# Moving the stages of a software pipeline, and shifting a side job's work towards it

## The chip, the cores and the metric

The kernel runs on one core of one Trainium2 chip. The metric is the device time of one execution, in microseconds (us).

## The reference

One transformer block follows another on 512 tokens of width 1024. The part that matters here is the end of the first block and the whole of the second one:

```python
# first block, last sublayer: every token picks 8 heads x 16 experts
act = jax.nn.gelu(jnp.einsum('td,tkd->tk', xt, peer_u[it]), approximate=False)
y = jnp.einsum('tk,tkd->td', gt * act, peer_v[it])
...
# second block
h = rms_norm(x, norm1_g) * (1 + sc1) + sh1
proj = h @ w_in                       # then gated linear attention and dilated attention
x = x + g1 * (mixed @ w_out)
h = rms_norm(x, norm2_g) * (1 + sc2) + sh2
u = causal_depthwise_conv(h @ w_up, conv_w, conv_b)     # width 3, 2 x 2816 channels
u_gate, u_val = jnp.split(u, 2, axis=-1)
x = x + g2 * ((jax.nn.silu(u_gate) * u_val) @ w_down)
```

All arithmetic is float32. The kernel gets there by splitting each factor of a product into a rounded high part and a remainder, and adding three products.

## The kernel before, in words

**The side job (Gather).** Each of 512 pairs (4 token tiles x 128 picks) is one *step*. GpSimd issues an indirect DMA (L2230) that brings 128 rows of 8 KB, 1.05 MB, into a slot of a ring of 9. VectorE forms 128 dot products (L2243), ScalarE applies GELU and the gate and spreads the result on a diagonal (L2264, L2266, L2271), TensorE multiplies the diagonal with the second half of the rows (L2282 for the first 256 steps; L2302, two steps at a time, after that). A step's slot comes free when its product is done. The first 259 steps run by themselves. The rest run beside the second block's work on its first two token tiles: each phase of that work has a number of *units*, and `side(count, units)` spreads `count` steps evenly over them. At the end of a unit VectorE, ScalarE and TensorE each do that unit's steps, in program order with the unit's own work. ScalarE waits for VectorE's dot product, so it can't start the next unit's work before that. What is left at the end runs by itself (`finish_gather`).

**Order of the whole.** First block; 259 steps alone; then for token tiles 0 and 1, with steps beside it, `second_front` (norm, input projection, `gla`, attention, output projection) and `second_ffn`; the remaining steps; then for tiles 2 and 3, with no side job, `second_front` and `second_ffn` again. Names that begin with m20 and f0 are the first pass, m22 and f2 the second.

**The feed-forward loop (`ffn_half`).** There are NF = 22 chunks of 128 channels. A chunk has 4 units v = 4c .. 4c+3 of the up-projection. Per unit, ScalarE rounds 128 x 512 weights (L2843, "high cut"), VectorE makes the remainder (L2903), TensorE does 12 matmuls of 256 columns (L2878 to L2880). Then per chunk: ScalarE scales the result and adds the bias (IDENT, L2859), VectorE adds the other two taps of the convolution (TAPS, L2916 to L2920), ScalarE does SILU (L2864), VectorE multiplies (MULT, L2927), ScalarE and VectorE split the down weights and the product (SPLIT, L2850 to L2852 and L2907, L2909), and TensorE does 12 matmuls of 512 columns (DOWN, L2889 to L2891). All engines run the same loop over v; a constant says at how many units behind the chunk's first one each of these is placed in the order. Within one v, TensorE does the unit, then DOWN, then the side steps; ScalarE the high cut, SPLIT, IDENT, SILU, side; VectorE the remainder, SPLIT, TAPS, MULT, side.

Three waits tie the engines together. The rounded down weights `wcut` have one buffer, so SPLIT of chunk c waits on ScalarE until DOWN of chunk c-1 is finished (`downed`). Raw weights come through a ring, which SyncE refills in this order:

```python
for v in ENDS:
    if RAW <= v < UNITS:
        sp.wait_ge(lo_made, v - RAW + 1)
        load(v)
    c = chunk(v, SPLIT + 1)
    if c is not None and c + RD < NF:
        sp.wait_ge(w_lo, c + 1)       # VectorE has made the remainder of the down weights (L2907)
        load_down(c + RD)
```

and TensorE waits for the remainder of each unit (`lo_made`) and, at DOWN, for `a_lo` and `w_lo`. The first pass has rings of 6 raw and 1 down buffers and 5 cut buffers; the second 12, 3 and 8. `Ahead(d, raw, down, E, ED)` says how many of them are loaded during the norm phase before the loop, whose end waits for those loads.

Of the kernel before, what the change touches and what calls it, by code (L numbers as in the profile page):

```python
# [25 lines left out]
KD = D // P  # L26
# [14 lines left out]
DIL_H, DIL_E = 8, 64  # L41
DFF = 2816
NF = DFF // P
# [905 lines left out]
def project_loads(jobs):  # L949

    wd = jobs[0][0]
    return lambda raw: [(raw[:, k, 0:wd.shape[1]], wd[k * P:(k + 1) * P, :]) for k in range(raw.shape[1])]
# [139 lines left out]
def out_loads(w_dram):  # L1092

    return lambda raw: [(raw[:, r, :], w_dram[r * P:(r + 1) * P, :]) for r in range(2)]
# [1680 lines left out]
def ffn_half(nc, name, consts, resid, d, kept, group, hs, cut, ring, u, conv, before, side=ALONE, out_dram=None):  # L2775
# [7 lines left out]
    raw, down, E, ED = ring.raw, ring.down, ring.early, ring.early_down  # L2783
    RAW, CUT, RD = len(raw), len(cut), len(down)
    UP = 2 if side.BANKS else 4
    gate = kept.rows[:, 1, :]
    cw, cb = conv["cw"], conv["cb"]
    UNITS = 4 * NF
    IDENT, TAPS, SILU, MULT, SPLIT, DOWN = 8, 9, 10, 11, 13, 11
    with Phase(nc, name) as ph:  # L2790
        wcut = ph.line("wcut", [P, 2, D])
        acut = ph.line("acut", [P, 2, TOK])
# [7 lines left out]
        chunk = lambda v, lag: (v - lag) // 4 if (v - lag) % 4 == 0 and 0 <= (v - lag) // 4 < NF else None  # L2800
        up = lambda c: acc[:, c % UP, :].rearrange("p (g q) -> p g q", g=2)
        tap = lambda c, g, j: cw[:, c * 6 + g * 3 + j:c * 6 + g * 3 + j + 1]
        ENDS = range(UNITS + SPLIT)
        block = ph.straight()

        @block.sync
        def _(sp):
# [6 lines left out]
            def load_down(c):  # L2814
                sp.dma_start(down[c % RD], ring.lower(c)).then_inc(down_landed[c % RD], 16)  # L2815
# [3 lines left out]
            for c in range(ED, RD):  # L2819
                load_down(c)  # L2820
            for v in ENDS:
                if RAW <= v < UNITS:
# [13 lines left out]
        def _(act):  # L2836
            for v in ENDS:
                if v < UNITS:
# [29 lines left out]
        def _(pe):  # L2868
            for v in ENDS:
                if v < UNITS:  # L2870
# [28 lines left out]
        def _(dve):  # L2899
            for v in ENDS:  # L2900
                if v < UNITS:
# [38 lines left out]
def second_front(nc, consts, resid, mod, d, kept, group, space, inputs, pacer=None):  # L2940

    n = len(group)
    TOK = n * P
    cols = slice(group[0] * P, group[0] * P + TOK)
    seen = (group[-1] + 1) * P
    name = f"m2{group[0]}"
    part = lambda i: mod[:, i * KD:(i + 1) * KD]
    side = (lambda count, units: pacer.take(count, units)) if pacer is not None else (lambda count, units: ALONE)
    with Phase(nc, name) as ph:
        feature_major = lambda j: inputs[:, j * 4 * TOK:(j + 1) * 4 * TOK].rearrange("p (c q) -> p c q", q=TOK)  # L2950
        qT, qkT, grT = (feature_major(j) for j in range(3))
        gv = inputs[:, 12 * TOK:].rearrange("p (t e) -> p t e", t=n)
        head_gains = Tables(ph, g_q=([P, 1], d["q_norm_g"]), g_k=([P, 1], d["k_norm_g"]))
        aq, ak = space[:, :, 0:512], space[:, :, 512:]
        mixT = space.rearrange("p t n -> p (t n)").rearrange("p (k q) -> p k q", k=KD)
        with Phase(nc, name + "g") as ph2:
            gla_tables = Tables(ph2, wg=([GLA_RANK, 2, P], d["gla_w_gate"].rearrange("r (c p) -> r c p", p=P)), bg=([P, 2], d["gla_b_gate"]),
                                gn=([P, 1], d["gla_norm_g"]), mask=([P, P], d["c_gla_mask"]), keep=([P, TOK], d["c_scan_keep"][:, 0:TOK]))
            lowT = ph2.sb("lowT", [GLA_RANK, TOK])
            made = Decays(ph2, ph2, consts["ident"], gla_tables, lowT, qkT) if pacer is None else None  # L2960
            with Phase(nc, name + "h") as ph3:
                hs = ph3.line("hs", [P, 2, KD, TOK])
                ring = Early(ph3.sb("raw", [P, 5 if pacer is not None else KD, BANK], side="right"), project_loads([(d["w_in_2"][:, 3 * 512 + GLA_RANK:4 * 512 + GLA_RANK], None)]))
                norm_transpose(nc, name + "n", consts, resid, hs, d["norm1_g"], mod=(part(1), part(0)), tokens=group, early=[ring, head_gains] + ([gla_tables] if made is not None else []),
                               keep=space, side=side(10, n))
                tok = lambda dst: ("tok", [(P, i * P, dst(i)) for i in range(n)])
                feat = lambda fn, dst: ("feat", fn, [dst[:, j, :] for j in range(4)])
                c_att = 3 * 512 + GLA_RANK
                low = [(1536, GLA_RANK, ("feat", ACT.Copy, [lowT[:, :]]))]
                att = [(c_att, 512, tok(lambda i: aq[:, i, :])), (c_att + 512, 512, tok(lambda i: ak[:, i, :]))]  # L2970
                rest = [(c_att + 1024, 512, tok(lambda i: kept.av[:, group[i], :])), (0, 512, feat(ACT.Copy, qkT)),
                        (512, 512, tok(lambda i: gv[:, i, :])), (1024, 512, feat(ACT.Silu, grT))]
                order = att + rest + low if pacer is not None else att + low + rest
                jobs = [(d["w_in_2"][:, c:c + width], o) for c, width, o in order]
                with Phase(nc, name + "i") as ph4:
                    beside = side(68, len(jobs) * KD)
                    guest = HeadNorm(ph4, consts, aq, ak, (head_gains["g_q"], head_gains["g_k"]), qT, kept.kT[:, :, cols], n, beside)
                    if made is not None:
                        guest = Two(guest, made)
                    project(nc, name + "p", hs, jobs, ring, [gla_tables] if made is None else [], guest, tokens=TOK, side=beside)  # L2980
            gla(nc, name + "l", consts, qkT, gv, lowT, grT, gla_tables, mixT, kept.state, group, [], side(36, 7 + n), made)
        dilated = Tables(ph, table=([P, DIL_H, seen], d["c_dilated"][:, :, SEQ - seen:]))
        out_ring = Early(ph.sb("out_ring", [P, 2, D]), out_loads(d["w_out_2"]))
        at = lambda x: lambda h: x[64 * (h % 2):64 * (h % 2) + 64, h // 2, :]
        attention(nc, name + "a", consts, at(qT), at(kept.kT), kept.av, None, dilated, 0, DIL_E ** -0.5, mixT[:, 4:8, :], [out_ring],
                  tiles=group, slots=2 if pacer is not None else 4, side=side(40, DIL_H * n // 2 + 1))
        out_project(nc, name + "o", mixT, d["w_out_2"], KD, resid, out_ring, gate=kept.rows[:, 0, :], tiles=group, side=side(34, 2 * KD - 2))


def second_ffn(nc, consts, resid, mod, d, kept, out, group, pacer=None, space=None, lent=None):  # L2990

    name = f"f{group[0]}"
    hosted = pacer is not None
    part = lambda i: mod[:, i * KD:(i + 1) * KD]
    side = (lambda count, units: pacer.take(count, units)) if hosted else (lambda count, units: ALONE)
    with Phase(nc, name) as ph:
        hs = ph.line("hs", [P, 2, KD, len(group) * P])
        if hosted:
            cuts = ph.line("cut", [P, 5, 2, 4, P])
            down = [lent[:, 0:D]]  # L3000
            raw = [lent[:, D + 512 * r:D + 512 * r + 512].rearrange("p (k n) -> p k n", k=4) for r in (2, 3, 4, 5, 0, 1)]
            u = space.rearrange("p i (g q) -> p i g q", g=4)[:, :, 0:2, :]
        else:
            cuts = ph.line("cut", [P, 8, 2, 4, P])
            raws, downs = ph.sb("raw", [P, 12, 4, P]), ph.sb("down", [P, 3, D])
            down, raw = [downs[:, r] for r in range(3)], [raws[:, r] for r in range(12)]
            u = ph.sb("u", [P, 2, 2, len(group) * P])[:]
        cut = [cuts[:, r] for r in range(cuts.shape[1])]
        conv = Tables(ph, cw=([P, NF * 6], d["conv_w"].rearrange("p i g j -> p (i g j)")), cb=([P, NF * 2], d["conv_b"].rearrange("p i g -> p (i g)")))
        ring = Ahead(d, raw, down, 4, 0)  # L3010
        norm_transpose(nc, name + "n", consts, resid, hs, d["norm2_g"], mod=(part(4), part(3)), tokens=group, early=[conv, ring], keep=space, side=side(6, len(group)),
                       whole=lent[:, 0:2 * KD * P].rearrange("p (i k n) -> p i k n", i=2, k=KD) if hosted else None)
        ffn_half(nc, name + "m", consts, resid, d, kept, group, hs, cut, ring, u, conv, None if hosted else kept.before, side(56, 4 * NF + 13), None if hosted else out)


def program(nc, d, out, stop=9):
# [90 lines left out]
```

## Time and profile before

| | us |
|---|---|
| median of 3 runs (lowest, highest) | 2767.69 (2767.35, 2770.97) |
| the profiled execution, its own time | 2770.97 |
| its span, first to last instruction | 2769.1 |
| busy: TensorE matmul / VectorE / ScalarE / GpSimd | 2159.7 / 1688.3 / 1168.9 / 667.9 |
| mean DMA rate over the span | 259 GB/s |

No engine is busy all the time; matmuls are pipelined, so 78% of the span for TensorE is more than its real load. Times below are counted from the start of the span.

### The profile page before, as it was taken

The page shows a single profiled execution, that of the slowest core. Times are in us where ns is not written, and L with a number is a line of the kernel's source. Part 1 is how long each engine was busy: PE and PEld are TensorE (multiplying, and loading weights), DVE is VectorE, ACT ScalarE, POOL GpSimd, SP SyncE. Part 2 cuts the span into 40 slices and gives each one's busy share as a digit, 9 for nine tenths or more (in the row PEclk, how much of TensorE's full clock was granted, in tenths as well). Part 3 has the DMA queues.
Part 4 walks back from the last instruction along what each step waited for, and adds up shares of the span by engine and source line. Part 5 has one row for each costly group of instructions (what it writes and reads, how often), then busy time and mean ns, then how long its engine had stood idle before and what let it go on. Part 6 is the DMA issues. An engine that isn't in the chain of part 4 may idle for free. (4 is left out here: it accounts for less than half of the span.)

```text
span 2769.1 us, 30946 instructions
## 1 busy us (share of the span) xinstructions
PE 2159.7 (78%) x10330; PEld 1321.1 (48%) x10330; DVE 1688.3 (61%) x3745; ACT 1168.9 (42%) x2853; POOL 667.9 (24%) x612
## 2 busy tenths in 40 slices
PE   6999888979876878777577765775787876876987
PEld 6778755766332323222234311222565654746876
DVE  6673356446889888774555563654555555545666
ACT  3223355133433333333433453643556664534443
POOL 0210030003444544443333442442211110100000
PEclk9999988989999999999798976887898998978999
DMA  7663101224999999999897997997777673414443
GB/s 262 212 192 97 36 7 33 88 101 194 422 421 421 381 421 408 421 393 421 359 415 296 389 405 289 386 420 320 276 258 269 238 258 119 122 69 146 156 152 104
DMA packets 168783, 718.36 MB, mean 259 GB/s; under 512 B 23040, under 2 KB 39712, under 8 KB 102960
## 3 DMA queue, kind: packets, MB, share of 16 engines
q0 software_dynamic: 73728, 536.90, 47.9%
q1 hardware_dynamic: 94896, 179.47, 20.0%
q8 instruction: 84, 1.38, 0.2%
q14 instruction: 75, 0.61, 0.1%
HBM read 714.17 MB, written 2.10 MB: 259 GB/s over the span
## 5 line engine op out<-in xcount | busy, mean ns | idle before, releaser
L2230 POOL DMA_INDIRECT peer_w<-in_peer_uv,peer_eidx x510 | 570.5, 1119 | 1020.4 <-PE peer_Y L2302 614.5
L2282 PE MATMUL peer_Y<-peer_w,peer_diag 128*128 128x512 f32 x1016 | 500.1, 627 | 136.5 <-ACT peer_diag L2271 130.1
L2243 DVE CUSTOM_DVE_ANT_0 peer_w<-peer_w,peer_xtok 128x1024 f32<-128x1024 f32 x382 | 466.0, 1221 | 143.4 <-DMA peer_w<-in_peer_uv,peer_eidx 142.1
L2302 PE MATMUL peer_Y<-peer_w,peer_diag 64*64 64x512 f32 x2048 | 325.3, 710 | 121.2 <-ACT peer_diag L2271 94.3
L2264 ACT ACTIVATE peer_a<-peer_dots 128x1 f32<-128x1 f32 x512 | 103.6, 202 | 704.2 <-DVE peer_dots L2243 703.5
L2282 PEld LDWEIGHTS peer_Y<-peer_w,peer_diag 128*128 128x128 f32 x1016 | 181.8, 194 | 450.2 <-ACT peer_diag L2271 297.9
L2302 PEld LDWEIGHTS peer_Y<-peer_w,peer_diag 64*64 64x64 f32 x2048 | 59.6, 147 | 328.2 <-PE peer_Y L2302 147.4
L2243 DVE CUSTOM_DVE_ANT_0 peer_w<-peer_w,peer_xrot 128x1024 f32<-128x1024 f32 x128 | 156.1, 1219 | 17.9 <-DMA peer_w<-in_peer_uv,peer_eidx 13.7
L2266 ACT ACTIVATE peer_a<-peer_a,peer_gates 128x1 f32<-128x1 f32 x512 | 150.8, 294 | 16.6
L2903 DVE TENSOR_TENSOR f_cut<-peer_qT,f_cut 128x512 fp32r<-128x512 f32 x88 | 60.7, 691 | 136.5 <-ACT f_cut L2843 136.4
L1084 ACT ACTIVATE p_cut<-m1h_raw 128x512 fp32r<-128x512 f32 (+2 forms) x96 | 58.2, 609 | 198.0 <-PE p_acc L1031 115.5
L1058 DVE TENSOR_TENSOR p_cut<-m1h_raw,p_cut 128x512 fp32r<-128x512 f32 (+2 forms) x96 | 65.9, 689 | 99.3 <-ACT p_cut L1084 99.3
L2878 PE MATMUL f0m_acc<-f_hs,f_cut 128*128 128x256 f32 x352 | 104.3, 296 | 12.2 <-DVE f_cut L2903 9.8
L2878 PE MATMUL f2m_acc<-f_hs,f_cut 128*128 128x256 f32 x352 | 101.2, 287 | 8.6 <-DVE f_cut L2903 8.5
L2271 ACT ACTIVATE peer_diag<-all_ident,peer_a 128x128 f32<-128x128 f32 x256 | 102.7, 401 | 9.1 <-PE peer_Y L2282 0.8
L2903 DVE TENSOR_TENSOR f_cut<-f_raw,f_cut 128x512 fp32r<-128x512 f32 x88 | 60.3, 689 | 75.9 <-ACT f_cut L2843 75.5
L2271 ACT ACTIVATE peer_diag<-peer_halves,peer_a 128x64 f32<-128x64 f32 x256 | 89.1, 348 | 31.3 <-PE peer_Y L2302 23.4
L2879 PE MATMUL f0m_acc<-f_hs,f_cut 128*128 128x256 f32 x352 | 101.1, 287 | 0.0
L2880 PE MATMUL f0m_acc<-f_hs,f_cut 128*128 128x256 f32 x352 | 100.9, 287 | 0.0
L2879 PE MATMUL f2m_acc<-f_hs,f_cut 128*128 128x256 f32 x352 | 100.8, 286 | 0.0
L2880 PE MATMUL f2m_acc<-f_hs,f_cut 128*128 128x256 f32 x352 | 100.6, 286 | 0.0
L2889 PE MATMUL f0m_sums<-f0m_wcut,f0m_acut 128*128 128x512 f32 x88 | 45.6, 519 | 62.3 <-DVE f0m_acut L2909 62.3
(549 smaller groups left out, 4744.3 us busy)
## 6 DMA issues: line engine op xcount, KB each, us to landing
m_gates<-in_w_ada SPq DMA_DIRECT2D x48, 512.0 KB, 4.1
peer_qT<-in_w_up SPq DMA_DIRECT2D x88, 256.0 KB, 6.4
f_raw<-in_w_up SPq DMA_DIRECT2D x88, 256.0 KB, 5.2
m1h_raw<-in_w_in SPq DMA_DIRECT2D x80, 256.0 KB, 3.2
m20h_raw<-in_w_in SPq DMA_DIRECT2D x48, 256.0 KB, 7.3
m22h_raw<-in_w_in SPq DMA_DIRECT2D x48, 256.0 KB, 3.2
peer_qT<-in_w_down SPq DMA_DIRECT2D x22, 512.0 KB, 5.7
f_down<-in_w_down SPq DMA_DIRECT2D x22, 512.0 KB, 3.9
```

The source lines that it names most:

```text
L1058: dve.tensor_tensor(cut[:, u % CUT, 1, 0:n], raw[:, u % RAW, 0:n], cut[:, u % CUT, 0, 0:n].bitcast(F32), ALU.subtract).then_inc(lo_made, 1)
L2230: pool.indirect_dma_start(self.slot(n).rearrange("p c n -> p (c n)"), None, self.uv_dram, bass.IndirectOffsetOnAxis(self.col(self.eidx, n) ...
L2243: dve.tensor_tensor_reduce(u, u, x, 1.0, 0.0, ALU.mult, ALU.add, self.col(self.dots, n)).then_inc(self.dotted, 1)
L2264: act.activation(self.col(self.a, n), self.col(self.dots, n), ACT.Gelu).then_inc(self.gelued, 1)
L2266: act.activation(self.col(self.a, n), self.col(self.a, n), ACT.Copy, scale=self.col(self.gates, n)).then_inc(self.weighed, 1)
L2271: act.activation(self.stationary(n), mask[:], ACT.Copy, scale=self.col(self.a, n)).then_inc(self.spread, 1)
L2282: ins = pe.matmul(self.Y[:, h, :], self.stationary(n), self.slot(n)[:, 1, h * BANK:(h + 1) * BANK], start=(k == 0), stop=(k == PICKS - 1))
L2302: ins = pe.matmul(self.Y[out, h, :], self.stationary(n + j)[rows, :], self.slot(n + j)[rows, 1, h * BANK:(h + 1) * BANK], start=(k == 0 an ...
L2878: pe.matmul(up(c)[:, g, :], hi[:, j, :], hs[:, 0, k, :], start=(k == 0), stop=False)
L2879: pe.matmul(up(c)[:, g, :], hi[:, j, :], hs[:, 1, k, :], start=False, stop=False)
L2880: ins = pe.matmul(up(c)[:, g, :], lo[:, j, :], hs[:, 0, k, :], start=False, stop=(k == KD - 1))
L2903: dve.tensor_tensor(cut[v % CUT][:, 1], raw[v % RAW], cut[v % CUT][:, 0].bitcast(F32), ALU.subtract).then_inc(lo_made, 1)
```

## The change

It moves the stages of the feed-forward loop in the order of v (each of the first five three units earlier, DOWN one later, so that DOWN now stands two units behind SPLIT and not two ahead), takes 34 side steps out of the first pass of `second_front`, puts 32 more beside the first pass of the feed-forward loop, and loads 12 raw and 3 down buffers ahead in the second pass, instead of 4 and none. The steps left for the end go from 6 to 8.

```diff
@@ ffn_half
-    IDENT, TAPS, SILU, MULT, SPLIT, DOWN = 8, 9, 10, 11, 13, 11
+    IDENT, TAPS, SILU, MULT, SPLIT, DOWN = 5, 6, 7, 8, 10, 12
...
-        ENDS = range(UNITS + SPLIT)
+        ENDS = range(UNITS + DOWN)
@@ second_front
-                               keep=space, side=side(10, n))
+                               keep=space, side=side(8, n))
...
-                    beside = side(68, len(jobs) * KD)
+                    beside = side(56, len(jobs) * KD)
...
-            gla(..., group, [], side(36, 7 + n), made)
+            gla(..., group, [], side(30, 7 + n), made)
...
-                  ..., side=side(40, DIL_H * n // 2 + 1))
+                  ..., side=side(32, DIL_H * n // 2 + 1))
-        out_project(..., side=side(34, 2 * KD - 2))
+        out_project(..., side=side(28, 2 * KD - 2))
@@ second_ffn
-        ring = Ahead(d, raw, down, 4, 0)
+        ring = Ahead(d, raw, down, 4 if hosted else 12, 0 if hosted else 3)
...
-        ffn_half(..., side(56, 4 * NF + 13), ...)
+        ffn_half(..., side(88, 4 * NF + 12), ...)
```

## Rows read from the trace of the kernel before

**Rows 1.** Windows by stage: start:end, length, engines busy, granted clock, DMA share, GB/s.

```profile
1362.00:1590.00 228.00, 170.38 (x984) 82.14 (x978) 123.06 (x212) 93.02 (x279) 81.02 (x74) 0.92 0.94 371
1590.00:1913.00 323.00, 210.79 (x1192) 65.03 (x1192) 176.04 (x348) 152.57 (x444) 122.07 (x114) 0.80 0.94 382
1948.00:2305.00 357.00, 280.76 (x1760) 207.86 (x1760) 208.33 (x384) 208.44 (x410) 57.31 (x53) 0.90 0.72 257
2528.00:2769.00 241.00, 203.36 (x1320) 185.29 (x1320) 152.12 (x338) 107.76 (x197) 0.00 (x0) 0.95 0.46 148
```

**Rows 2.** Waits in the first feed-forward loop, 1948 to 2305: total us, times, longest.

```profile
PE f0m_sums L2889 <- DVE f0m_acut L2909: 62.3, 20, 6.4
```

**Rows 3.** Waits in the second feed-forward loop, 2528 to 2769.

```profile
ACT f_cut L2843 <- DMA f_raw<-in_w_up: 50.9, 31, 4.2
PE f2m_sums L2889 <- DVE f2m_acut L2909: 32.1, 18, 2.8
...
ACT f2m_wcut L2850 <- PE f2m_sums L2891: 2.3, 2, 1.8
```

**Rows 4.** The chain that ended last, 2528 to 2769: shares, then two pieces (start, us).

```profile
by line: DMA f_raw<-in_w_up 41.6%; DVE f2m_wcut L2907 10.8%; issue 9.4%; ACT f2m_wcut L2850 8.4%; ACT f_cut L2843 4.9%; ACT f_u L2859 3.7%; PE f2m_sums L2889 2.9%; SPq L2812 2.7%; PE f2m_sums L2891 2.3%; PE f2m_sums L2890 2.3%; SPq L2815 2.
...
2547.90 1.24 DVE f2m_wcut L2907
...
2703.90 1.24 DVE f2m_wcut L2907
```

**Rows 5.** Timeline of one chunk's period in the second loop: start, us, engine, line.

```profile
2620.22 1.23 DVE L2907 TENSOR_TENSOR f2m_wcut<-f_down,f2m_wcut 128x1024 fp32r<-128x1024 f32 x1 [0.25 <-ACT f2m_wcut L2850]
...
2621.47 0.33 SPq L2815 DMA_DIRECT2D f_down<-in_w_down  x1
...
2621.94 0.39 PE L2889 MATMUL f2m_sums<-f2m_wcut,f2m_acut 128*128 128x512 f32 x1
...
2624.71 0.28 PE L2878 MATMUL f2m_acc<-f_hs,f_cut 128*128 128x256 f32 x1
...
2626.65 0.63 ACT L2843 ACTIVATE f_cut<-f_raw 128x512 fp32r<-128x512 f32 x1 [2.21 <-DMA f_raw<-in_w_up]
...
2627.32 0.69 DVE L2903 TENSOR_TENSOR f_cut<-f_raw,f_cut 128x512 fp32r<-128x512 f32 x1 [2.73 <-ACT f_cut L2843]
...
2629.93 1.05 ACT L2850 ACTIVATE f2m_wcut<-f_down 128x1024 fp32r<-128x1024 f32 x1
...
2631.01 1.23 DVE L2907 TENSOR_TENSOR f2m_wcut<-f_down,f2m_wcut 128x1024 fp32r<-128x1024 f32 x1 [0.26 <-ACT f2m_wcut L2850]
...
2632.62 0.67 PE L2889 MATMUL f2m_sums<-f2m_wcut,f2m_acut 128*128 128x512 f32 x1 [2.00 <-DVE f2m_acut L2909]
...
2633.09 0.63 PE L2890 MATMUL f2m_sums<-f2m_wcut,f2m_acut 128*128 128x512 f32 x1
```

**Rows 6.** Timeline of ScalarE's high cuts in the input projection, first pass.

```profile
1407.84 0.61 ACT L1084 ACTIVATE m20p_cut<-m20h_raw 128x512 fp32r<-128x512 f32 x1
...
1411.17 0.61 ACT L1084 ACTIVATE m20p_cut<-m20h_raw 128x512 fp32r<-128x512 f32 x1
...
1415.65 0.62 ACT L1084 ACTIVATE m20p_cut<-m20h_raw 128x512 fp32r<-128x512 f32 x1
```

**Rows 7.** Timeline of ScalarE's high cuts in the first feed-forward loop.

```profile
2168.14 0.63 ACT L2843 ACTIVATE f_cut<-peer_qT 128x512 fp32r<-128x512 f32 x1 [0.17 <-DMA peer_qT<-in_w_up]
...
2169.57 0.62 ACT L2843 ACTIVATE f_cut<-peer_qT 128x512 fp32r<-128x512 f32 x1
...
2176.48 0.61 ACT L2843 ACTIVATE f_cut<-peer_qT 128x512 fp32r<-128x512 f32 x1
...
2182.40 0.61 ACT L2843 ACTIVATE f_cut<-peer_qT 128x512 fp32r<-128x512 f32 x1
...
2185.72 0.62 ACT L2843 ACTIVATE f_cut<-peer_qT 128x512 fp32r<-128x512 f32 x1
...
2187.50 0.61 ACT L2843 ACTIVATE f_cut<-peer_qT 128x512 fp32r<-128x512 f32 x1
```

More of the change, by code:

```diff
@@ L2980, in second_front @@
                     project(nc, name + "p", hs, jobs, ring, [gla_tables] if made is None else [], guest, tokens=TOK, side=beside)
-            gla(nc, name + "l", consts, qkT, gv, lowT, grT, gla_tables, mixT, kept.state, group, [], side(36, 7 + n), made)
+            gla(nc, name + "l", consts, qkT, gv, lowT, grT, gla_tables, mixT, kept.state, group, [], side(30, 7 + n), made)
         dilated = Tables(ph, table=([P, DIL_H, seen], d["c_dilated"][:, :, SEQ - seen:]))
@@ L2985, in second_front @@
         attention(nc, name + "a", consts, at(qT), at(kept.kT), kept.av, None, dilated, 0, DIL_E ** -0.5, mixT[:, 4:8, :], [out_ring],
-                  tiles=group, slots=2 if pacer is not None else 4, side=side(40, DIL_H * n // 2 + 1))
-        out_project(nc, name + "o", mixT, d["w_out_2"], KD, resid, out_ring, gate=kept.rows[:, 0, :], tiles=group, side=side(34, 2 * KD - 2))
+                  tiles=group, slots=2 if pacer is not None else 4, side=side(32, DIL_H * n // 2 + 1))
+        out_project(nc, name + "o", mixT, d["w_out_2"], KD, resid, out_ring, gate=kept.rows[:, 0, :], tiles=group, side=side(28, 2 * KD - 2))
 def second_ffn(nc, consts, resid, mod, d, kept, out, group, pacer=None, space=None, lent=None):
@@ L3009, in second_ffn @@
         conv = Tables(ph, cw=([P, NF * 6], d["conv_w"].rearrange("p i g j -> p (i g j)")), cb=([P, NF * 2], d["conv_b"].rearrange("p i g -> p (i g)")))
-        ring = Ahead(d, raw, down, 4, 0)
+        ring = Ahead(d, raw, down, 4 if hosted else 12, 0 if hosted else 3)
         norm_transpose(nc, name + "n", consts, resid, hs, d["norm2_g"], mod=(part(4), part(3)), tokens=group, early=[conv, ring], keep=space, side=side(6, len(group)),
                        whole=lent[:, 0:2 * KD * P].rearrange("p (i k n) -> p i k n", i=2, k=KD) if hosted else None)
-        ffn_half(nc, name + "m", consts, resid, d, kept, group, hs, cut, ring, u, conv, None if hosted else kept.before, side(56, 4 * NF + 13), None if hosted else out)
+        ffn_half(nc, name + "m", consts, resid, d, kept, group, hs, cut, ring, u, conv, None if hosted else kept.before, side(88, 4 * NF + 12), None if hosted else out)
 def program(nc, d, out, stop=9):
```

## The prediction, made before the changed kernel was run

> **What bounds the kernel now.** I read the windows by stage first, to have a length for each stage that the change touches: the input projection 228 us, the rest of the front (gla, attention, output projection) 323 us, the first feed-forward loop 357 us, the second 241 us [rows 1]. Then the waits of the two loops. They invite a wrong reading: TensorE stands still at L2889 for 62.3 us in the first loop and 32.1 us in the second, because DOWN comes ahead of the SPLIT that feeds it [rows 2, 3], and the change puts DOWN behind SPLIT. But an idle engine only costs something if it is on the path. The chain that ended last answers that: in the second loop it runs through the DMA of the up weights (41.6%), L2907 and L2850, and hardly through matmuls [rows 4]. The timeline of one chunk shows why. When VectorE has made the remainder of the down weights (2620.22 + 1.23 = 2621.45), SyncE is released, issues the down load (2621.47) and only then the next four up loads. The first lands so late that ScalarE cuts it at 2626.65, after waiting for the DMA; two more cuts and the next L2850 (2629.93) follow, and the next L2907 ends at 2632.24 [rows 5]. So the loop is a circle: L2907, load, cut, cut, cut, L2850, L2907. It takes 10.8 us here and on average (2703.90 - 2547.90) / 15 = 10.4 us [rows 4]. The ring of 12 buffers doesn't help, as SyncE stands at its wait for `w_lo` whatever is free. TensorE fits inside.
>
> In the front and in the first loop I look at the distance between ScalarE's high cuts, because ScalarE waits in each unit for VectorE's dot product. In the projection a unit with one side step lasts 1411.17 - 1407.84 = 3.33 us, one with two 1415.65 - 1411.17 = 4.48 us [rows 6]. In the first loop units without a step last 1.43 us (2168.14 to 2169.57) or 1.78 us (2185.72 to 2187.50), those with one 3.32 us (2182.40 to 2185.72), or 6.91 us (2169.57 to 2176.48) where SPLIT and TAPS are in the unit too [rows 7].
>
> **The change part by part.**
>
> *Fewer steps in the front.* Of the 34 steps taken away, 12 are in the projection, where 68 steps on 56 units become 56: each was the second of its unit and cost 4.48 - 3.33 = 1.15 us, together -14. The other 22 (norm 2, gla 6, attention 8, output projection 6) stand several to a unit. Their price is bounded by 1.15 us, a further dot product behind another, and by the time per step of the stages they are in, 323 us for 36 + 40 + 34 = 110 steps, 2.94 us, with the DMA engines at 0.94 [rows 1]. I take 1.9, near the middle, as both the transfers and the chain are nearly full: -42. Together -56, between -39 and -79.
>
> *More steps in the first feed-forward loop.* 56 steps on 101 units become 88 on 100. Nearly every added step makes a unit without one into one with one, so the price isn't 1.15 but the difference of the two kinds of unit: 3.32 - 1.43 = 1.9 us, and 6.91 - 1.78 = 5.1 us in the unit with SPLIT and TAPS [rows 7]. Part of the latter is hidden today: the longer the unit, the shorter the wait for the load that was issued in it. Lower bound 1.15, the bare second step of the projection; upper bound 3.5, the mean of 1.9 and 5.1. I take 2.5, since most units don't hold SPLIT but some of the 5.1 is real: 32 x 2.5 = +80, between +37 and +112. That TensorE no longer waits 62.3 us for L2909 I cost at nothing: ScalarE and VectorE need 16 us and more per chunk (357 / 22) and hide it. Without that cover it would be a gain of up to 62.
>
> *The two more steps at the end* cost 1.15 to 2.94 us each: +3.
>
> *The moved stages, second feed-forward loop.* Against each other IDENT to SPLIT keep their distances, and the loads still wait for the same L2907: that part of the circle doesn't change. What changes is DOWN. It stood at v = 4c+11, long done when ScalarE came to the next L2850, at 4c+17 (2.3 us of waiting in the whole stage [rows 3]). Now DOWN of chunk c stands at 4c+12, behind unit 4c+12, and that unit's weights are the first of the four loads that SyncE issues only after L2907 of chunk c (at 4c+10). And L2850 of chunk c+1, at 4c+14, waits for `downed`, since `wcut` has one buffer. So TensorE's unit and DOWN enter the circle: L2907, load, cut, remainder, unit, DOWN, L2850, L2907. Behind the waiting L2850 stand on ScalarE the split of the product and all cuts; behind the next L2907 on VectorE stands SyncE. Worked out from the end of L2907 at 2621.45 [rows 5]: 5.20 us to the cut (2626.65), 1.36 to the end of the remainder (2627.32 + 0.69), 12 matmuls of the unit, 4 units being 2624.71 to (2632.62 - 2.00), 5.91, so 1.48; DOWN 2624.71 - 2621.94 = 2.77 and 0.2 for the drain of its last one; 1.05 + 0.03 for L2850, 1.23 for L2907. Sum 13.3 us, against 10.4.
>
> On top of this comes the clock. After its wait of 2.00 us at 2632.62 TensorE starts its 512-column matmuls 0.47 us apart (2633.09 - 2632.62), against 2.77 / 12 = 0.23 when it had been busy before: that is the 1.2 GHz level against 2.4 [rows 5]. In the new circle TensorE works 4 x 1.48 + 2.77 = 8.7 of 13.3 us and idles 4.6, just before the unit and DOWN. Full clock gives 13.3; half clock for all of unit and DOWN gives 13.3 + 1.5 + 2.8 = 17.6. The granted clock of the whole stage is 0.95 though it holds 18 such waits [rows 1, 3], so the lower level comes after some of them only; with longer waits I take a third of the 4.3 us, 1.4, and 14.7. The Trainium skill (TensorE: Matmul & The Clock Gate, section Loop structure matters more than you think) says that a loop nest with a long DMA wait ahead of its matmuls runs them at the lower clock; by that rule it would be 17.6 in every chunk. The row at 2632.62 agrees with it.
>
> Loads come with 19 of the 21 circles, so 19 x 14.7 = 279. Today it is 18 x 10.4 = 187 and, for the last, about 8, together 195 (at full clock 19 x 13.3 = 253, at half 334). The two remaining circles lose their wait and shorten to about 5.6 (DOWN, L2850, L2907: 2.8 + 1.1 + 1.2, and 0.5 for handing over), an estimate, for -3. So +81, between +55 and +136. In the first loop the same circle exists, but there 88 steps already keep ScalarE at some 18 us a chunk, above it; it is in the +80.
>
> *More loads ahead of the second loop.* 12 raw and 3 down buffers, 4.7 MB, must land before the norm phase ends; at the 371 to 382 GB/s of rows 1 that is 13 us, so the norm phase may end a few us later, and the first units of the loop start without their waits: longest wait for an up load 4.2 us [rows 3]. I cost the two at nothing together, -5 to +5.
>
> Sum: -56 + 80 + 3 + 81 = +108 on the profiled execution's 2771.0, 2879. Its time is 3.3 us above the median of the runs, so I predict 2876.
>
> **The rivals.** *A, faster: TensorE's stall at L2889 is the bound.* Place: `a_lo` in both loops. Then 62.3 + 32.1 us go [rows 2, 3], the front gives 56, the 32 steps cost only TensorE's share, say 1.1 us each, +35, and 3 at the end: -113, 2655. It decides if the load's landing follows TensorE and not L2907. For it speaks the size of the waits; against it the chain, which passes through the load [rows 4]. *B, the circle of the second loop stays 10.4*, because DOWN is hidden after all: -56 + 80 + 3 = +27, 2795. Against it: the order in the code and 13.3 from rows. *C, half clock for unit and DOWN in every circle*: +27 + 136, 2931. For it the 0.47 us [rows 5]; against it that the granted clock over the whole loop is still 0.95, with such waits in 18 of its chunks [rows 1, 3]. This is the case that the page named above describes. *D, steps are cheap in the first loop and dear in the front:* -79 + 37 + 3 + 81 = +42, 2810.
>
> **How the numbers follow.** Forecast 0.50, C 0.17, D 0.13, B 0.12, A 0.08. The forecast's own range is 2835 to 2920. The range of 8 in 10 goes from B to beyond C: 2790 to 2945. A measurement of this kernel tells 0.2% (5.5 us) from no change. Slower has 0.50 + 0.17 + 0.13 + 0.12 less 0.02 for mixtures of B and D that end near zero: 0.90; same 0.02; faster 0.08.
>
> **What would show it.** In the second loop L2850 waits for L2891 some 19 times, about 2 to 5 us each, and L2907 comes every 13 to 18 us; the wait of L2889 for L2909 is gone. The front's windows shrink by 14 and 42 us. The first loop grows from 357 to about 437 us, with high cuts 3.3 us apart or more nearly everywhere. I am wrong if the second loop's L2907 still comes every 10.4 us, or if the first loop grows by less than 37 us.

## The result, and the profile after

| | before | after |
|---|---|---|
| median of 4 runs (lowest, highest), us | 2767.52 (2764.69, 2770.97) | 2849.57 (2843.55, 2861.61) |
| the profiled execution, its own time | 2770.97 | 2851.38 |
| its span | 2769.1 | 2849.6 |
| mean granted clock | 0.906 | 0.889 |

After takes 1.0302 times as long as before, with a 95% interval of 1.0266 to 1.0337. It is slower by 82 us, where 108 were forecast (2876 us).

First the span is cut at the first transpose or matmul of each stage. All stage lengths from here on, of the experiments too, are taken that way. They are somewhat longer than the windows of [rows 1], because the first loop here includes its tail and the steps left at the end.

| stage, us | before | after | difference | forecast |
|---|---|---|---|---|
| input projection | 224.2 | 206.2 | -18.0 | -14 |
| other front: norm, gla, attention, output projection, norm of the first loop | 387.3 | 344.9 | -42.4 | -42 |
| first feed-forward loop and the steps left | 372.9 | 438.1 | +65.2 | +83 |
| norm ahead of the second loop | 12.2 | 17.4 | +5.2 | 0 |
| second feed-forward loop | 240.9 | 310.5 | +69.6 | +81 |

The stages not in the table differ by under 2 us. The sum is +80 for the two profiled executions. Each length comes from one profiled execution. Among the kernels below, stages whose code is the same differ by up to 5 us (the front of e2_counts 552.6, of e10_dec_wcut2 548.0), so smaller differences are not read as an effect unless they come back. The windows of after, one for each of [rows 1] and in their columns:

```profile
1364.00:1571.00 207.00, 155.43 (x875) 80.47 (x876) 108.92 (x188) 82.13 (x242) 64.50 (x60) 0.92 0.89 337
1571.00:1848.00 277.00, 185.22 (x1031) 60.42 (x1029) 149.53 (x306) 136.03 (x384) 102.30 (x94) 0.80 0.92 366
1888.00:2305.00 417.00, 329.40 (x1996) 221.21 (x2000) 242.54 (x443) 233.55 (x503) 92.06 (x85) 0.87 0.80 298
2539.00:2850.00 311.00, 230.64 (x1320) 207.24 (x1320) 151.55 (x338) 109.50 (x197) 0.00 (x0) 0.86 0.32 103
```

In the last window every engine has the same instructions as before (1320, 338, 197), and they need 70 us more. So nothing was added there: it is waiting. The waits of that window, total us, times, longest:

```profile
PE f2m_acc L2878 <- DVE f_cut L2903: 83.4, 38, 13.8
...
DVE f2m_wcut L2907 <- ACT f2m_wcut L2850: 80.5, 22, 6.9
ACT f2m_wcut L2850 <- PE f2m_sums L2891: 68.1, 21, 5.8
...
ACT f_cut L2843 <- DMA f_raw<-in_w_up: 46.9, 30, 2.6
...
PE f2m_sums L2889 <- DVE f2m_acut L2909: 5.6, 2, 2.8
```

The wait that the change aims at is gone: L2889 behind L2909 fell from 32.1 to 5.6 us. In its place ScalarE stands 68.1 us at L2850, behind the last matmul of DOWN; before it was 2.3 us [rows 3]. The wait for the loads is as long as it was (46.9 against 50.9). The chain that ended last now has DOWN's three lines and L2878 in it, which were nearly absent in [rows 4]:

```profile
by line: DMA f_raw<-in_w_up 27.2%; DVE f2m_wcut L2907 8.7%; ACT f2m_wcut L2850 7.5%; PE f2m_acc L2878 7.3%; PE f2m_sums L2889 7.2%; PE f2m_sums L2890 6.9%; PE f2m_sums L2891 6.7%; DVE f_cut L2903 5.1%; PE f2m_acc L2880 5.0%; PE f2m_acc L287
```

One period of the second loop in the timeline of after, the counterpart of [rows 5]:

```profile
2681.14 1.23 DVE L2907 TENSOR_TENSOR f2m_wcut<-f_down,f2m_wcut 128x1024 fp32r<-128x1024 f32 x1 [2.69 <-ACT f2m_wcut L2850]
...
2682.77 1.86 SPq L2812 DMA_DIRECT2D f_raw<-in_w_up  x4
...
2685.57 0.58 PE L2878 MATMUL f2m_acc<-f_hs,f_cut 128*128 128x256 f32 x1 [2.75 <-DVE f_cut L2903]
...
2688.01 1.30 ACT L2843 ACTIVATE f_cut<-f_raw 128x512 fp32r<-128x512 f32 x2 [2.64 <-DMA f_raw<-in_w_up]
...
2688.67 0.69 DVE L2903 TENSOR_TENSOR f_cut<-f_raw,f_cut 128x512 fp32r<-128x512 f32 x1 [3.15 <-ACT f_cut L2843]
...
2689.41 0.39 PE L2878 MATMUL f2m_acc<-f_hs,f_cut 128*128 128x256 f32 x1 [0.91 <-DVE f_cut L2903]
...
2690.95 0.40 PE L2889 MATMUL f2m_sums<-f2m_wcut,f2m_acut 128*128 128x512 f32 x1
...
2693.47 0.39 PE L2891 MATMUL f2m_sums<-f2m_wcut,f2m_acut 128*128 128x512 f32 x1
...
2693.95 1.06 ACT L2850 ACTIVATE f2m_wcut<-f_down 128x1024 fp32r<-128x1024 f32 x1 [3.21 <-PE f2m_sums L2891]
...
2695.05 1.23 DVE L2907 TENSOR_TENSOR f2m_wcut<-f_down,f2m_wcut 128x1024 fp32r<-128x1024 f32 x1 [3.58 <-ACT f2m_wcut L2850]
```

From the end of one L2907 (2682.37) to the end of the next (2696.28) it is 13.9 us: 5.6 to the cut, 1.4 to the end of the remainder, 1.6 for the unit, 3.0 for DOWN, 2.3 for L2850 and L2907. The row at 2685.57 is unit 4c+11: it waited for VectorE and not for its weights, and runs while the load of unit 4c+12 is under way. Over the 19 periods that have loads the mean is 13.93 us, between 12.8 and 16.4; before it was 10.30.

In the first loop ScalarE's high cuts show the added steps. They are 3.34, 6.90, 4.48 and 3.67 us apart, and pairs under 2 us apart, as in [rows 7], have become rare: 9 of the 87 distances in the whole loop are such pairs, 29 in before.

```profile
1970.98 0.61 ACT L2843 ACTIVATE f_cut<-peer_qT 128x512 fp32r<-128x512 f32 x1
...
1974.32 0.61 ACT L2843 ACTIVATE f_cut<-peer_qT 128x512 fp32r<-128x512 f32 x1
...
1981.22 0.61 ACT L2843 ACTIVATE f_cut<-peer_qT 128x512 fp32r<-128x512 f32 x1
...
1985.70 0.61 ACT L2843 ACTIVATE f_cut<-peer_qT 128x512 fp32r<-128x512 f32 x1
...
1989.37 0.62 ACT L2843 ACTIVATE f_cut<-peer_qT 128x512 fp32r<-128x512 f32 x1
```

### The profile page after: what moved, and what is told of

Its sections match the earlier page's. It is cut to its first block and busy times, and to the rows that moved or that the text cites. A ratio compares the mean times of both kernels' runs of the same rounds, so it can differ in the third digit from the quotient of the medians.

```text
span 2849.6 us, 30940 instructions
## 1 busy us (share of the span) xinstructions
PE 2203.8 (77%) x10330; PEld 1353.7 (48%) x10330; DVE 1688.0 (59%) x3745; ACT 1169.5 (41%) x2853; POOL 667.2 (23%) x612
## 5 line engine op out<-in xcount | busy, mean ns | idle before, releaser
L2302 PE MATMUL peer_Y<-peer_w,peer_diag 64*64 64x512 f32 x2048 | 331.7, 723 | 115.6 <-ACT peer_diag L2271 95.4
L2302 PEld LDWEIGHTS peer_Y<-peer_w,peer_diag 64*64 64x64 f32 x2048 | 60.7, 150 | 318.7 <-PE peer_Y L2302 150.9
L2878 PE MATMUL f2m_acc<-f_hs,f_cut 128*128 128x256 f32 x352 | 115.8, 329 | 83.6 <-DVE f_cut L2903 83.4
L2878 PE MATMUL f0m_acc<-f_hs,f_cut 128*128 128x256 f32 x352 | 114.8, 326 | 79.3 <-DVE f_cut L2903 79.3
L2878 PEld LDWEIGHTS f0m_acc<-f_hs,f_cut 128*128 128x128 f32 x352 | 74.6, 212 | 118.2 <-DVE f_cut L2903 100.1
L2878 PEld LDWEIGHTS f2m_acc<-f_hs,f_cut 128*128 128x128 f32 x352 | 77.8, 221 | 93.9 <-DVE f_cut L2903 93.1
L2880 PE MATMUL f2m_acc<-f_hs,f_cut 128*128 128x256 f32 x352 | 110.5, 314 | 0.0
L2879 PE MATMUL f2m_acc<-f_hs,f_cut 128*128 128x256 f32 x352 | 110.3, 313 | 0.0
L2880 PE MATMUL f0m_acc<-f_hs,f_cut 128*128 128x256 f32 x352 | 108.3, 308 | 0.0
L2879 PE MATMUL f0m_acc<-f_hs,f_cut 128*128 128x256 f32 x352 | 108.2, 307 | 0.0
L2271 ACT ACTIVATE peer_diag<-all_ident,peer_a 128x128 f32<-128x128 f32 x256 | 102.7, 401 | 11.9 <-PE peer_Y L2282 3.7
## 6 DMA issues: line engine op xcount, KB each, us to landing
m20h_raw<-in_w_in SPq DMA_DIRECT2D x48, 256.0 KB, 12.8
```

What stands on the lines that cost most here:

```text
L2271: act.activation(self.stationary(n), mask[:], ACT.Copy, scale=self.col(self.a, n)).then_inc(self.spread, 1)
L2302: ins = pe.matmul(self.Y[out, h, :], self.stationary(n + j)[rows, :], self.slot(n + j)[rows, 1, h * BANK:(h + 1) * BANK], start=(k == 0 an ...
L2878: pe.matmul(up(c)[:, g, :], hi[:, j, :], hs[:, 0, k, :], start=(k == 0), stop=False)
L2879: pe.matmul(up(c)[:, g, :], hi[:, j, :], hs[:, 1, k, :], start=False, stop=False)
L2880: ins = pe.matmul(up(c)[:, g, :], lo[:, j, :], hs[:, 0, k, :], start=False, stop=(k == KD - 1))
```

## The experiments

The medians are of 4 or 5 runs (10 for e3_early). Each ratio is to the kernel before, run on the same chip.

| kernel | median us | ratio (95%) | front | first loop | norm | second loop |
|---|---|---|---|---|---|---|
| before | 2767.5 | 1 | 611.5 | 372.9 | 12.2 | 240.9 |
| after | 2849.6 | 1.0302 (1.0266 to 1.0337) | 551.1 | 438.1 | 17.4 | 310.5 |
| e1_lags | 2847.7 | 1.0307 (1.0268 to 1.0347) | 610.6 | 384.2 | 12.1 | 310.5 |
| e2_counts | 2804.7 | 1.0143 (1.0103 to 1.0183) | 552.6 | 464.9 | 12.2 | 238.2 |
| e3_early | 2772.7 | 1.0025 (1.0005 to 1.0045) | 614.1 | 366.8 | 17.8 | 236.6 |
| e4_down8 | 2854.4 | 1.0324 (1.0284 to 1.0364) | 550.3 | 465.9 | 17.4 | 287.8 |
| e9_down11 | 2802.7 | 1.0124 (1.0105 to 1.0143) | 551.7 | 453.7 | 18.4 | 248.5 |
| e5_wcut2 | 2780.3 | 1.0051 (1.0035 to 1.0067) | 551.9 | 433.8 | 17.6 | 238.5 |
| e6_before_dec | 2699.3 | 0.9756 (0.9737 to 0.9775) | 612.0 | 338.4 | 12.2 | 204.9 |
| e8_after_dec | 2806.6 | 1.0146 (1.0121 to 1.0170) | 548.1 | 422.1 | 18.1 | 281.5 |
| e10_dec_wcut2 | 2729.0 | 0.9868 (0.9841 to 0.9896) | 548.0 | 422.3 | 17.5 | 208.8 |
| e11_dec_front16 | 2685.2 | 0.9713 (0.9690 to 0.9735) | 629.2 | 301.4 | 12.1 | 206.0 |

### The three parts of the change, each alone

**e1_lags**: before, with only the new places of the stages.

```diff
-    IDENT, TAPS, SILU, MULT, SPLIT, DOWN = 8, 9, 10, 11, 13, 11
+    IDENT, TAPS, SILU, MULT, SPLIT, DOWN = 5, 6, 7, 8, 10, 12
-        ENDS = range(UNITS + SPLIT)
+        ENDS = range(UNITS + DOWN)
-    side(56, 4 * NF + 13)
+    side(56, 4 * NF + 12)
```

> Lags alone, with the counts and the early loads of the kernel before. Circle theory (DOWN of a chunk, queued behind a unit whose weights are loaded only after L2907, sits between one L2907 and the next): the second loop goes from 241 to about 310 us, as in the changed kernel (circle 13.9 us against 10.4), the front stays at its 226 and 320 us, and the first loop, whose units carry only 56 steps, gets the circle too: its load lands some 7 us after L2907, so 7 + 1.4 + 1.5 + 2.8 + 2.3 = 15 us or more against 15.1 now, +0 to +40 us. Total +70 to +110. Rival, the steps moved into the first loop make most of the loss: total under +40.

The places alone give the whole of the second loop, 310.5 us, the same as after. In the first loop, with 56 steps, they cost 11 us. There TensorE's wait at L2889 went from 62.3 to 1.8 us, and ScalarE's wait for DOWN came in its place:

```profile
ACT f0m_wcut L2850 <- PE f0m_sums L2891: 23.4, 15, 3.6
...
PE f0m_sums L2889 <- DVE f0m_acut L2909: 1.8, 2, 1.2
```

Neither the step counts nor the early loads are needed for the loss.

**e2_counts**: before, with only the new numbers of steps (8, 56, 30, 32, 28 in the front, 88 in the loop).

> The numbers of steps alone, with the lags and early loads of the kernel before. My price list: front -56 (61 measured in the changed kernel), first loop +80 (65 measured there), end +3: total +7 to +27, the second loop unchanged at 241 us. Rival, the lags were what made the first loop slow in the changed kernel: then the front gives its 60 us here and the first loop grows by much less than 60, total below 0.

The total missed: 2804.7 us is 41 above the 2763.3 of before in the same series, where +7 to +27 was expected. The second loop stays at 238.2 and the front gives its 59 us, but the first loop grows by 92, 2.9 us a step and not 2.5. More than that: it is 27 us longer than in after, which has the same 88 steps. The waits of e2_counts in the first loop say what the new places save there:

```profile
PE f0m_sums L2889 <- DVE f0m_acut L2909: 96.8, 22, 7.1
ACT peer_diag L2271 <- PE peer_Y L2302: 47.2, 19, 4.8
```

TensorE stands 96.8 us at DOWN (62.3 before, [rows 2]). The side products L2302 stand behind DOWN in TensorE's order, and ScalarE's next diagonal (L2271) waits for them, 47.2 us in all (3.8 in before). In after that wait is 6.1 us over the whole loop. So with 88 steps TensorE's stall does reach ScalarE, by way of the side job.

**e3_early**: before, with only the early loads, `Ahead(d, raw, down, 4 if hosted else 12, 0 if hosted else 3)`.

> 12 raw and 3 down buffers loaded ahead in the second pass, nothing else. The norm phase of the second pass, 12 us from its transposes to the first matmul of the loop, lasts some 5 us longer (17 measured in the changed kernel); the first L2907 comes 19.7 us after the first matmul before, 16.7 in the changed kernel, so 3 us are won back. Total 0 to +4. Rival, the early loads hide the waits for up loads: -10 to -50.

The norm ends 5.6 us later and the loop takes 4.3 less. The whole is 0.25% slower, between 0.05% and 0.45%: a small loss, where 0 to 4 us were expected and 1 to 12 lie in the interval.

### Is it the circle through DOWN?

**e5_wcut2**: after, with two buffers of the rounded down weights (and of the split product) in the second pass, so that L2850 doesn't wait for the DOWN just ahead of it.

```diff
-        wcut = ph.line("wcut", [P, 2, D])
-        acut = ph.line("acut", [P, 2, TOK])
+        WB = 1 if side.BANKS else 2
+        wcuts, acuts = ph.line("wcut", [P, WB, 2, D]), ph.line("acut", [P, WB, 2, TOK])
...
-                    if c >= 1:
-                        act.wait_ge(downed, c)
+                    if c >= WB:
+                        act.wait_ge(downed, c - WB + 1)
```

(Each engine then takes `wcuts[:, c % WB]` and `acuts[:, c % WB]`.)

> The changed kernel with two buffers for wcut and acut in the second loop only, DOWN left at 12. Circle theory: L2850 waits for the DOWN before the last, the circle is 10.4 us, second loop about 240 us in place of 310, total about 2780. Rival, the order of the load and the unit alone makes the loss and not the buffer: second loop stays near 310 us.

This decides it. With the new places kept, one more buffer brings the second loop from 310.5 to 238.5 us and the period from 13.93 to 10.38, which is before's circle.

**e9_down11**: after, with DOWN at 11 instead of 12, `side(88, 4 * NF + 11)`.

> The changed kernel with one number different: DOWN at 11 in place of 12, so ahead of the unit whose weights come with the load that L2907 releases. Circle theory: DOWN ends some 7.4 us after L2907 (unit 11 at 3.2 to 4.6, then 2.8), L2850 needn't wait for it, the circle is 10.4 us again and the second loop lasts about 240 us in place of 310; total about 2775 to 2790. The run with DOWN at 8 gave 12.6 us, because there three units stand between DOWN and the IDENT that L2850 is queued behind; here none does. Rival, any early place of IDENT costs some 50 us: total 2820 or more.

The second loop is 248.5 us, so 62 of its 70 us hang on one unit of DOWN's place: at 4c+11 it comes ahead of unit 4c+12, whose weights are the first of the burst. The first loop takes 453.7 us, 16 more than in after, so the total missed. In its waits ScalarE stands 36.7 us at loads (12.4 in after's):

```profile
ACT f_cut L2843 <- DMA peer_qT<-in_w_up: 36.7, 12, 8.5
```

Why the loads are late there stays open.

**e4_down8**: after, with DOWN at 8, ahead of SPLIT as it was, `= 5, 6, 7, 8, 10, 8`; the loop then ends with SPLIT, and `side(88, 4 * NF + 10)`.

> The changed kernel with DOWN at 8 in place of 12, so again two units ahead of SPLIT; all else as changed. Circle theory: the second loop's L2907 comes every 10.4 us again, the wait of L2850 for L2891 (68 us there) goes, the wait of L2889 for L2909 comes back, total about 2770 + 20 = 2780 to 2795. Rival, the earlier place of IDENT and the others right behind the units (IDENT waits for a matmul group just issued) makes the loss: total stays near 2850.

The expectation failed. The first loop took 465.9 us, as in e2_counts, where DOWN also stands ahead of SPLIT beside 88 steps; L2889 and L2271 wait 97.0 and 43.6 us, as there. The second took 287.8 us with a period of 12.59, and it is a different circle:

```profile
PE f2m_sums L2889 <- DVE f2m_acut L2909: 61.2, 22, 3.7
...
ACT f_u L2859 <- PE f2m_acc L2880: 53.0, 22, 6.3
```

L2850 hardly waits now (3.0 us). But DOWN of chunk c, at 4c+8, waits for L2907 of the same chunk, and on TensorE units 4c+9 to 4c+11 stand behind DOWN. IDENT of chunk c+2, at 4c+13, waits for the matmuls of unit 4c+11 (L2859, 53.0 us), and ScalarE's L2850 of chunk c+1, at 4c+14, stands behind that IDENT. So the circle is L2907, DOWN, three units, IDENT, L2850, L2907, with no load in it: the chain that ended last has none from 2590 to 2800. In the kernel before, DOWN stood at 4c+11, behind unit 4c+11 and not ahead of it, and its stall held no IDENT.

### Loosening SyncE's order

**e6_before_dec**: before, with SyncE's wait for `w_lo` put later in its order, by 8 units in the second pass and by 3 in the first, so that up loads no longer stand behind it.

```diff
-                c = chunk(v, SPLIT + 1)
+                c = chunk(v, SPLIT + 1 + (3 if side.BANKS else 8))
```

> The kernel before with SyncE's wait for w_lo put later in its order, 8 units in the second loop and 3 in the first, so that the up loads run ahead of L2907. If the circle through the load is what bounds the second loop, it becomes bound by TensorE's 8.7 us a chunk in place of 10.4: second loop about 205 us in place of 241; the first loop loses part of its 39 us of waits for loads, 350 to 370 in place of 373. Total 2710 to 2735. Rival, VectorE and ScalarE bound the loops anyway: under 10 us gained.

It gained more than expected: 2699.3 us, 0.9756 of before. The second loop fell by 36 us to 204.9, at 8.5 us a period in its steady part, and the first by 34. The windows of the two loops:

```profile
1948.00:2286.00 338.00, 278.79 (x1800) 203.05 (x1800) 212.86 (x396) 210.58 (x421) 56.87 (x53) 0.93 0.75 270
2492.00:2697.00 205.00, 193.40 (x1320) 180.28 (x1320) 151.73 (x338) 106.04 (x198) 0.00 (x0) 0.97 0.53 175
```

TensorE's matmuls are busy 193 of 205 us in the second loop: it has become TensorE's loop. The chain that ended last says the same: from 2520 to 2680 nearly all of it is the matmuls of L2878 to L2880 and L2889 to L2891. That the order on the issuing queue, not the ring or the DMA rate, held the loads back is shown with it.

**e8_after_dec**: after, with the same line.

> The changed kernel with the same later wait of SyncE. The load leaves the circle, so what DOWN waits for is there early and DOWN's place stops to matter: second loop 200 to 210 us in place of 310, first loop 430 in place of 438, total 2735 to 2750. Rival, DOWN at 12 costs by itself (one wcut buffer): second loop stays at 290 or more.

This failed too: 281.5 us for the second loop, where the expectation had the circle cut. The wait `ACT f2m_wcut L2850 <- PE f2m_sums L2891` is still 68.3 us. One period:

```profile
2575.40 1.23 DVE L2907 TENSOR_TENSOR f2m_wcut<-f_down,f2m_wcut 128x1024 fp32r<-128x1024 f32 x1 [3.07 <-ACT f2m_wcut L2850]
...
2579.09 0.68 DVE L2903 TENSOR_TENSOR f_cut<-f_raw,f_cut 128x512 fp32r<-128x512 f32 x1
...
2579.82 0.39 PE L2878 MATMUL f2m_acc<-f_hs,f_cut 128*128 128x256 f32 x1 [2.74 <-DVE f_cut L2903]
...
2584.29 0.40 PE L2889 MATMUL f2m_sums<-f2m_wcut,f2m_acut 128*128 128x512 f32 x1
...
2587.28 1.06 ACT L2850 ACTIVATE f2m_wcut<-f_down 128x1024 fp32r<-128x1024 f32 x1 [3.52 <-PE f2m_sums L2891]
...
2588.37 1.23 DVE L2907 TENSOR_TENSOR f2m_wcut<-f_down,f2m_wcut 128x1024 fp32r<-128x1024 f32 x1 [3.89 <-ACT f2m_wcut L2850]
```

No load is waited for. While VectorE stands at L2907 of chunk c (4c+10), the taps of the next chunk and the remainder of unit 4c+11 stand behind it in its order. That remainder (2579.09) starts 3.7 us after L2907 did, TensorE's units 4c+11 and 4c+12 follow from 2579.82, DOWN at 2584.29, and L2850 after DOWN. So the circle through DOWN has two branches from L2907 to the unit ahead of DOWN: one over SyncE and the load, one over VectorE's own order. The chain that ended last agrees: from 2560 to 2760 it has no DMA in it, and 13.3% is the taps (L2916). Cutting one leaves the other, 12.44 us a period instead of 13.93.

**e10_dec_wcut2**: after, with both repairs.

> The changed kernel with both repairs: SyncE's wait for w_lo later in its order, and two buffers for wcut and acut in the second loop. Circle theory with two branches: each repair closes only one thing. The later wait takes the load out (13.9 to 12.4 us a chunk as measured), but DOWN at 12 is still behind units 11 and 12, whose remainders VectorE makes after TAPS, and one buffer lets L2850 wait for it; two buffers cut that. So 8.5 us a chunk as in the kernel before with the later wait, second loop about 205 us in place of 281, total about 2725 to 2735. Rival, the early place of IDENT has a price of its own: 9.5 us a chunk or more, second loop over 225.

As expected. The second buffer cuts both branches at L2850, and with SyncE's order loosened too the second loop is 208.8 us, near e6_before_dec's 204.9. There the new places cost next to nothing any more, and gain nothing either. The 30 us by which the kernel still stands behind e6_before_dec are +84 in the first loop, -64 in the front, 5 in the norm and 4 here.

**e11_dec_front16**: e6_before_dec, with 16 steps moved the other way, out of the first loop into the front (76, 38, 44 and 36 steps, and 40 in the loop).

> The kernel before with the later wait (2699 us), and 16 steps moved the other way, from the first feed-forward loop (56 to 40) to the front (projection 68 to 76, gla 36 to 38, attention 40 to 44, output projection 34 to 36). By the prices measured so far, 61 / 34 = 1.8 us a step in the front and 92 / 32 = 2.9 in the loop: +29 and -46, -17. By the cuts of rows 7, 2 us a step in the loop: +29 and -32, -3. So 2680 to 2696. Rival, the front is at the DMA rate there (2.9 us a step, 0.94 busy) and the loop, without its load waits, gives only 2: +46 and -32, +14, 2713.

2685.2 us, 0.9713 of before and the fastest kernel here, inside the expected range, though the front's +29 was too much. The front grew by 17.2 us, 1.1 a step (6.0 for 8 steps in the projection, 11.2 for the other 8); the first loop fell by 37.0, 2.3 a step. A step is dearer in the loop than in the front in this direction also.

## Why the prediction was right in its direction, and where its steps missed

**The circle through DOWN is shown.** The prediction's order L2907, load, cut, remainder, unit, DOWN, L2850, L2907 is the one in the timeline of after; e1_lags makes it with the places alone, e5_wcut2 undoes it with a buffer, e9_down11 with one unit of DOWN's place. The full-clock sum of 13.3 us compares with 13.9 in the period shown: the load's way took 5.6 and not 5.20, the other terms are within 0.11 of theirs. Over the 19 periods the load's way averages 5.1, so the 5.20 was right and the period shown has one of the long ones. L2850 waited 21 times for 68.1 us where the prediction had some 19 waits of 2 to 5 us.

**The clock's term was too large.** This is the term of the second loop that was mis-sized. The sum had 1.4 us a period for it; the mean period of 13.93 leaves about 0.6 above the 13.3. Read term by term it is the same: from L2878's start to L2850's, unit and DOWN take 5.1 us on average, against 4.5 in the period shown. Nearly all of that excess falls into 6 of the 19 periods. The prediction also had TensorE idle for 4.6 us in one piece, just before the unit and DOWN. The row at 2685.57 shows that it is in two: 2.75 us ahead of unit 4c+11, then 0.91 ahead of unit 4c+12. In one of the long periods the unit and DOWN took 6.3 us from L2878's start to L2850's (2660.99 to 2667.29), against 4.5 in the period above (2689.41 to 2693.95), and DOWN's first three matmuls take 1.23 us, 0.41 each, before the pace is 0.23 again (2664.95 to 2665.64 is three):

```profile
2660.99 0.58 PE L2878 MATMUL f2m_acc<-f_hs,f_cut 128*128 128x256 f32 x1 [0.81 <-DVE f_cut L2903]
...
2663.72 0.63 PE L2889 MATMUL f2m_sums<-f2m_wcut,f2m_acut 128*128 128x512 f32 x1
...
2664.95 0.40 PE L2889 MATMUL f2m_sums<-f2m_wcut,f2m_acut 128*128 128x512 f32 x1
...
2665.64 0.39 PE L2889 MATMUL f2m_sums<-f2m_wcut,f2m_acut 128*128 128x512 f32 x1
```

Rival C, the lower level in every period (17.6 us), is refuted by the mean of 13.93 and a granted clock of 0.86 in that stage. The Trainium skill (TensorE: Matmul & The Clock Gate, section Loop structure matters more than you think) shows a loop whose long DMA wait ahead of every matmul leaves TensorE at its lower clock. Taken for every chunk, as the prediction took it, that is C; the trace agrees in 6 of the 19 periods.

**The two last periods.** About 5.6 us was said of each. The last took 5.8, the one ahead of it 11.6. No load stands behind its L2907, but a last unit does, and 11.6 is near the 12.4 of the load-free branch in e8_after_dec; that it is this branch is inferred, not tried. Against this, the first L2907 came 3 us earlier in the loop than before (in e1_lags too, so the places suffice for that). The second loop's +69.6 instead of +81 is so made up: 19 x 0.77 = 15 less for the period (14.7 said, 13.93 measured), 6 more for this period, 3 less at the start.

**The front** was right in both terms, -18 for -14 and -42 for -42. That the second fits so closely may be luck: e11_dec_front16 shows 1.4 us a step (11.2 for 8) when steps are added to gla, attention and output projection, not 1.9, and 0.75 in the projection, not 1.15.

**The first loop is where a step of the prediction was wrong.** I costed TensorE's wait at L2889 at nothing, since ScalarE and VectorE need longer, and took the added steps at 2.5 us. But the 16 us per chunk given for that (357 / 22) is the length of the loop with all its waits in it, and it is no proof that ScalarE never waits for TensorE. At 56 steps it hardly does (L2271, 3.8 us), at 88 it does. The runs show that the two don't add. The counts alone cost 92 us (2.9 a step), the places alone 11, both together 65 and not 103. With 88 steps the wait at DOWN grows to 96.8 us and holds back the side products, which ScalarE needs; the new places remove that and give 27 us back (it is DOWN's place: e4_down8, with only DOWN still ahead of SPLIT, stays at 465.9), so the change of places has a benefit where the side job is dense and a cost where it isn't. The result, +65 against +83 with the end's two steps, lies inside the bounds, but by two errors that cancel in part: steps too cheap, and the places' gain left out. And the sentence that the circle doesn't matter in the first loop was too strong: L2850 stood 23.4 us behind DOWN in e1_lags and 9.2 in after, and loosening SyncE's order alone took 34 us out of the loop in before and 16 in after.

**The early loads** cost 5 us in the norm. In e3_early the loop took 4 us less; in after they saved nothing that shows, as e1_lags has the same 310.5 us without them. So their term was +5 and not 0, at the edge of the range of -5 to +5.

**The other rivals.** A, TensorE's stall as the bound, is refuted: of 94.4 us of waits at L2889 in the two loops some 6 are left, all in the second, and the kernel became slower. B, a circle that stays at 10.4, is refuted by 13.93; it is what e5_wcut2 gives, 2780.3 where B said 2795. D had the steps cheap in the loop; they were dear, 2.9 alone.

Of my expectations for the experiments, e4_down8 and e8_after_dec failed for one reason: I had followed one circle and taken the loop to be free once it was cut. Each time another one, over an engine's own order, stood at 12.4 to 12.6 us.

## What to carry to other kernels

When a stage of a software pipeline is moved, don't ask only whose wait it removes: write down the circle from one use of a single-buffered tile to the next, with everything that stands in order behind each waiting instruction, the issuing queue included, and look for a second circle before cutting the first. A ring is only as deep as the order in which its refills are issued: one wait in that order left a ring of 12 without effect, and putting it later gained 2.4%. Price side work by the kind of unit it lands in and by what its product waits behind; here it was 1.1 to 1.8 us a step in the front and 2.3 to 2.9 in the first loop, and it changed with the places of the stages.

## What the runs showed of the hardware that was not expected

In e4_down8 the periods of the second loop mostly repeat as 11.5, 13.1, 13.1 us. Nothing differs in their instructions or, by the trace, in the idle time ahead of DOWN. Two of its starts:

```profile
2622.10 0.50 PE L2889 MATMUL f2m_sums<-f2m_wcut,f2m_acut 128*128 128x512 f32 x1 [2.74 <-DVE f2m_acut L2909]
...
2622.43 0.39 PE L2890 MATMUL f2m_sums<-f2m_wcut,f2m_acut 128*128 128x512 f32 x1
...
2622.66 0.39 PE L2891 MATMUL f2m_sums<-f2m_wcut,f2m_acut 128*128 128x512 f32 x1
...
2633.60 0.56 PE L2889 MATMUL f2m_sums<-f2m_wcut,f2m_acut 128*128 128x512 f32 x1 [2.73 <-DVE f2m_acut L2909]
...
2633.96 0.63 PE L2890 MATMUL f2m_sums<-f2m_wcut,f2m_acut 128*128 128x512 f32 x1
...
2634.82 0.63 PE L2889 MATMUL f2m_sums<-f2m_wcut,f2m_acut 128*128 128x512 f32 x1
```

After 2.74 us of idleness the matmuls come 0.23 us apart, the 2.4 GHz level; after 2.73 us they come 0.43 apart (2633.96 to 2634.82 is two), nearly the 1.2 GHz level. The granted clock is 1.00 in the 3 us from the first start and 0.63 in the 4.6 us from the second. The wait just ahead doesn't tell which level the matmuls after it get. The periods of this loop, and of e8_after_dec's (11.5 and 13.0 us, behind a wait of 2.74 us), have two lengths for that reason, and one period isn't enough to size such a loop.
